# Two attention stages of a two-block transformer kernel: VectorE closes an older step's output before it normalises the current one, instead of after

## The chip, the cores and the metric

One Trainium2 chip, one of its cores. The metric is the device time of one execution of the whole program in microseconds (us), lower is better; the kernel before is timed three times and the median is its time.

## What is computed

Two transformer blocks run one after the other on 512 tokens of 1024 features, in fp32. The change touches both kinds of attention that run query block by query block:

```python
# first block: three attentions over the same queries, mixed by gates, and a banded one with a sink
pc  = masked_softmax(q @ kc.T, cmp_end <= t)            # 31 compressed keys
p_s = masked_softmax(q @ kg.T + bias, pos <= t)         # selected blocks (all of them at 512 tokens)
p_w = masked_softmax(q @ kw.T + bias, window)
o_a = g0 * (pc @ vc) + g1 * (p_s @ vg) + g2 * (p_w @ vw)
p   = exp(sc - m) / (sum(exp(sc - m)) + exp(sink - m))  # sink attention, window of 128
o_b = p @ vv
# second block, second layer: banded attention over 256 context keys and up to 384 latent keys, with a sink
p   = softmax([q @ kc.T, mask(q @ kb.T), sink])[..., :-1]
out = (p @ v) * silu(gate)
```

Around them lie the projections, a norm before and after each part, an MLP, a differential attention, and the modulation vectors of the second block.

## The kernel before

Everything is written by hand in engine programs; every order is the order of the code, and each engine works its own list in that order. Names in the text: a step is one pair of q heads of both kv groups (four heads, REP) against one set of keys for one block of 128 queries; a group is the run of steps that add into one PSUM bank, and its last step has `last` set.

Stage one (A1, in the span from about 131 to 331 us) has 32 steps, eight for each query block i: six of the gated attentions (key kinds 0, 1 and compressed, for two pairs of heads), then two of the sink attention. The groups end at steps 5 and 7 of each eight, so there are 8 groups. Keys per step are 128(i+1), 31, or 128 to 256. Stage two (A2, about 1576 to 1726 us) has 16 steps, two for each of 2 x 4 query blocks, with 512 or 640 keys; each odd step ends a group, so there are 8 groups again.

Both stages run through the same four programs, with A the stage's plan:

- `attn_pe` on TensorE. For step n it issues the scores of step n+2 (L488), waits for `A.p` (the weights of step n are normalised, L495), then for each block of 128 keys transposes the weights into PSUM (`turn`, L507) and multiplies the transposed block before it with V (`weigh`, L518). In stage two the scores of the heads 2 and 3 of step n+2 come after the second transpose, and each score waits for a free one of only two score slots (`A.slots`), which VectorE frees in `minima`. In stage one TensorE works on gate projections between `turn` and `weigh` (`gate_tiles`, L313 and L317, six matmuls a block).
- `attn_act` on ScalarE. For step n: four Exp (L571) and a small one, then the copies of the transposed blocks of step n-1 out of PSUM (`turned(n-1)`, L555), in stage one with the copy of a finished gate tile and the split of a weight unit between them (L775, L298), then `finished(n-2)`, which is the high part of the output, `o1h` or `x1h` (L662, L673).
- `attn_dve` on VectorE. For step n: `minima(n+1)` (bias or mask added and row minimum taken, L606), the wait for the Exps of step n, the sum and reciprocal (L630 or L632, L634, and the gate multiplication L637 where there is one), four scalings of the weights (L641), of which the last raises `A.p`; then `finished(n-2)` if that step ends a group.
- The VectorE half of `finished` is `fin1_dve` in stage one: wait for ScalarE's `o1h` of the group (`A.oh`), subtract it from PSUM into `o1l` (L667). In stage two it is `fin2_dve`: multiply PSUM by the output gate into `ot` (L681), wait for ScalarE's `x1h` (`A.k2`), subtract into `x1l` (L684).

There are three buffers of weights for a stage, so `minima(n+1)` also waits for the transposes of step n-2. `between_dve` does nothing in either stage.

Of the kernel before, what the change touches and what calls it, by code (L numbers as in the profile page):

```python
# [68 lines left out]
def build(nc, t, out):  # L69
# [3 lines left out]
    with ExitStack() as ctx:  # L73
# [193 lines left out]
        class Own:  # L267

            n = 0

        def done(ins):
            Own.n += 1
            ins.then_inc(v_self, 1)

        def settle(v):
            v.wait_ge(v_self, Own.n)
# [315 lines left out]
        def attn_dve(v, A):  # L592
            def finished(n):
                if A.steps[n]["last"]:
                    A.finish["dve"](v, A, n, A.grp[n])

            def minima(n):
                st = A.steps[n]
                c = (n % 2) * REP
                if n >= A.sbn:  # L600

                    v.wait_ge(A.t, A.blk[n - A.sbn + 1])
                for r in range(REP):
                    m = n * REP + r
                    v.wait_ge(A.s, m + 1)
                    nc.vector.tensor_tensor_reduce(  # L606
                        out=A.sb[n % A.sbn][:, r, 0:st["keys"]], in0=A.sbank(m)[:, st["off"]:st["off"] + st["keys"]],
                        in1=st["bias"](r), scale=1.0, scalar=3e38, op0=ALU.add, op1=ALU.min,
                        accum_out=negm[:, c + r:c + r + 1]).then_inc(A.m, 1)
                nm_ = negm[:, c:c + REP]  # L610
                if st["clamp"]:
                    v.wait_ge(A.m, (n + 1) * REP)
                    nc.vector.tensor_scalar(nm_, nm_, BIG / 10, None, ALU.min).then_inc(mfix[A], 1)
                if st["sink"] is not None:
                    v.wait_ge(A.m, (n + 1) * REP)
                    k = st["sink"]

                    done(nc.vector.tensor_tensor(two(nm_), two(nm_), k(nsinks), ALU.min))
                    settle(v)
                    nc.vector.tensor_tensor(two(esk[:, c:c + REP]), k(sinks), two(nm_), ALU.add).then_inc(mfix[A], 1)  # L620

            minima(0)
            for n, st in enumerate(A.steps):
                c = (n % 2) * REP
                if n + 1 < len(A.steps):
                    minima(n + 1)
                v.wait_ge(A.e, 5 * (n + 1))
                su = sums[:, c:c + REP]
                if st["sink"] is not None:
                    done(nc.vector.tensor_tensor(rs[:, c:c + REP], su, esk[:, c:c + REP], ALU.add))  # L630
                else:
                    done(nc.vector.tensor_scalar(rs[:, c:c + REP], su, 1e-30, None, ALU.max))  # L632
                settle(v)
                done(nc.vector.reciprocal(wgt[:, c:c + REP], rs[:, c:c + REP]))  # L634
                if st["gate"] is not None:
                    settle(v)
                    done(nc.vector.tensor_tensor(two(wgt[:, c:c + REP]), two(wgt[:, c:c + REP]), st["gate"], ALU.mult))  # L637
                settle(v)
                for r in range(REP):
                    buf = A.sb[n % A.sbn][:, r, 0:st["keys"]]  # L640
                    ins = nc.vector.tensor_scalar(buf, buf, wgt[:, c + r:c + r + 1], None, ALU.mult)  # L641
                ins.then_inc(A.p, 1)
                if n >= 2:
                    finished(n - 2)
                A.between_dve(v, n)
            finished(len(A.steps) - 2)
            finished(len(A.steps) - 1)


        def two(x):  # L650
            return x.rearrange("p (r h) -> p r h", h=2)
# [847 lines left out]
        def _(v):  # L1499
# [137 lines left out]
            begin_after(v, "prep")  # L1637
            v.wait_ge(strips_in, 512)
            attn_dve(v, A1)
            end_phase(v, "nsa")  # L1640
            begin_after(v, "nsa")
# [326 lines left out]
            end_phase(v, "bqkv")  # L1968
            begin_after(v, "bqkv")
            attn_dve(v, A2)  # L1970
            end_phase(v, "battn")
            begin_after(v, "battn")
# [122 lines left out]
```

## Time and profile before

| | us |
|---|---|
| median of 3 runs | 1785.84 (1785.78 to 1788.29) |
| the profiled execution | 1788.29, of which its span 1786.2 |
| TensorE busy | 1597.6 (89% of the span) |
| VectorE busy | 982.2 (55%) |
| ScalarE busy | 754.7 (42%) |
| GpSimd busy | 510.4 (29%) |

The mean granted TensorE clock of the span is 0.952. The profiled execution is the slowest of the three runs. The chain that ended last is 55% TensorE, 10% VectorE, 4% ScalarE and 4% issue. Each span is one profiled execution on the core; a busy share is the time in which an engine executes, and waits on semaphores are not counted in it. A timeline row gives start, duration, engine, source line, operation and operands, and in brackets the idle time of the engine before it with what released it; where rows merge several equal operations, the duration is that of all of them together.

### The profile page before, as it was taken

To read this page: it belongs to the slowest core of one execution; us is meant where nothing else is said; L and a number is where in the kernel's file an instruction comes from. 1 tells how busy PE (TensorE), PEld (TensorE's weight loads), DVE (VectorE), ACT (ScalarE), POOL (GpSimd) and SP (SyncE) were. 2 spreads that over 40 slices of the span, in tenths; PEclk is the share of its full clock that TensorE was granted. 3 is DMA by queue.
4 is the path that set the end of the run, shared out by engine and by line. 5 is a ranking of instruction groups with operands and counts; after the bars stand their busy time and mean duration, and the time that the engine had idled before them with its cause. 6 is when DMAs were issued, how large, how long until landed. Compare 5 with 4: busy or idle time off the path is not lost.

```text
span 1786.2 us, 22955 instructions
## 1 busy us (share of the span) xinstructions
PE 1597.6 (89%) x7920; PEld 1198.9 (67%) x7920; DVE 982.2 (55%) x2216; ACT 754.7 (42%) x1390; POOL 510.4 (29%) x218
## 2 busy tenths in 40 slices
PE   7999999888699999995599999999988789978887
PEld 6876666666478888884377777777766568744455
DVE  7146553363886767687744465444652375146633
ACT  6227675424432323233434355443543532246642
POOL 4542232334144444542021112111124323310002
PEclk9999999989799999998699999999999979989998
DMA  6841212442245555553011111111111112210001
GB/s 193 174 121 48 72 54 72 182 154 94 82 152 162 171 170 171 162 176 106 24 48 36 36 36 36 46 35 35 35 36 48 48 59 72 83 36 1 1 13 59
DMA packets 48386, 149.13 MB, mean 83 GB/s; under 512 B 5782, under 2 KB 9110, under 8 KB 48184
## 3 DMA queue, kind: packets, MB, share of 16 engines
q1 hardware_dynamic: 37368, 112.97, 20.7%
q10 hardware_dynamic: 10944, 35.20, 6.0%
q8 instruction: 43, 0.70, 0.2%
q14 instruction: 31, 0.25, 0.0%
HBM read 141.53 MB, written 6.62 MB: 83 GB/s over the span
## 4 chain that ended last, share of the span: by engine, by line
PE 55%; DVE 10%; issue 4%; ACT 4%; DVEq 0%; ACTq 0%
PE ps L313 29%; PE ps L317 14%; PE ps L1136 3%; PE ps L1172 2%; PE ps L488 2%; DVE b_sb L606 1%; PE ps L518 1%; PE ps L507 1%; DVE xn L1789 1%; PE ps L1148 1%; DVE x2l L1781 1%; DVE ropea L1808 1%; ACT b_sb L571 1%; DVE sqsum L361 1%; DVE b_sb L641 1%
## 5 line engine op out<-in xcount | busy, mean ns | idle before, releaser
L878 POOL TENSOR_TENSOR w_l<-raw,w_h 128x1024 fp32r<-128x1024 f32 (+1 forms) x190 | 475.2, 2502 | 1044.6 <-ACT w_h L298 1044.6
L298 ACT ACTIVATE w_h<-raw 128x1024 fp32r<-128x1024 f32 x190 | 200.9, 1058 | 446.3 <-PE ps L313 388.6
L313 PE MATMUL ps<-x2h,w_h 128*128 128x512 f32 (+1 forms) x816 | 247.7, 372 | 46.6 <-DVE x2l L1781 21.4
L313 PE MATMUL ps<-x1h,w_h 128*128 128x512 f32 x584 | 240.0, 411 | 30.9 <-POOL w_l L878 19.4
L313 PE MATMUL ps<-x1h,w_l 128*128 128x512 f32 x584 | 232.1, 398 | 0.0
L317 PE MATMUL ps<-x1l,w_h 128*128 128x512 f32 x584 | 231.8, 397 | 0.0
L313 PE MATMUL ps<-x2h,w_l 128*128 128x512 f32 (+1 forms) x816 | 231.8, 352 | 0.0
L317 PE MATMUL ps<-x2l,w_h 128*128 128x512 f32 (+1 forms) x816 | 230.8, 351 | 0.0
L313 PEld LDWEIGHTS ps<-x2h,w_h 128*128 128x128 f32 x816 | 132.4, 192 | 97.6 <-issue 58.4
L1741 DVE CUSTOM_DVE_ANT_0 terms<-mraw,crow 128x1024 f32<-128x1024 f32 x96 | 179.3, 1868 | 2.7 <-issue 0.3
L313 PEld LDWEIGHTS ps<-x1h,w_h 128*128 128x128 f32 x584 | 112.5, 193 | 59.0 <-issue 20.2
L313 PEld LDWEIGHTS ps<-x2h,w_l 128*128 128x128 f32 x816 | 132.1, 192 | 21.1
L317 PEld LDWEIGHTS ps<-x2l,w_h 128*128 128x128 f32 x816 | 132.0, 192 | 20.4
L313 PEld LDWEIGHTS ps<-x1h,w_l 128*128 128x128 f32 x584 | 112.3, 192 | 24.6
L317 PEld LDWEIGHTS ps<-x1l,w_h 128*128 128x128 f32 x584 | 112.8, 193 | 20.7
L1858 DVE CUSTOM_DVE_ANT_0 a_p<-ps,small 128x768 f32<-128x768 f32 (+1 forms) x96 | 71.3, 776 | 68.8 <-issue 68.8
L313 PE MATMUL ps<-m_h,w_h 128*128 128x512 f32 x256 | 101.3, 396 | 3.0 <-DVE m_l L1727 3.0
L317 PE MATMUL ps<-m_l,w_h 128*128 128x512 f32 x256 | 100.7, 393 | 0.0
L313 PE MATMUL ps<-m_h,w_l 128*128 128x512 f32 x256 | 100.5, 393 | 0.0
L1394 ACT ACTIVATE a_p<-a_p,small 128x768 f32<-128x768 f32 (+1 forms) x96 | 75.1, 785 | 23.5 <-DVE small L1858 23.5
L606 DVE CUSTOM_DVE_ANT_0 b_sb<-ps,bm 128x512 f32<-128x512 f32 (+1 forms) x64 | 45.9, 755 | 38.5 <-PE ps L488 38.4
L885 POOL TENSOR_TENSOR g_stage<-g_stage,rstd 128x512 f32<-128x512 f32 x16 | 20.5, 1280 | 146.4 <-ACT g_stage L775 146.4
(278 smaller groups left out, 2452.2 us busy)
## 6 DMA issues: line engine op xcount, KB each, us to landing
raw<-in_w_mlp SPq DMA_DIRECT2D x64, 512.0 KB, 3.5
mraw<-in_w_mod ACTq DMA_DIRECT2D x51, 512.0 KB, 3.9
raw<-in_w_a SPq DMA_DIRECT2D x32, 512.0 KB, 3.5
raw<-in_w_att SPq DMA_DIRECT2D x25, 512.0 KB, 12.0
raw<-in_w_b SPq DMA_DIRECT2D x20, 512.0 KB, 3.4
raw<-in_w_g SPq DMA_DIRECT2D x16, 512.0 KB, 3.5
raw<-in_w_ao SPq DMA_DIRECT2D x9, 512.0 KB, 3.5
gates<-g_stage ACTq DMA_DIRECT2D x16, 256.0 KB, 2.2
```

What stands on the lines that cost most here:

```text
L298: nc.scalar.activation(split(u)[0], raw[:, u % RAW], ACT.Copy).then_inc(w_hi, 1)
L313: mm = nc.tensor.matmul(o, w[:, k], xh(k), start=(first and k == k0 and wi == 0), stop=(last and k == k1 - 1 and wi == 1))
L317: mm = nc.tensor.matmul(o, w[:, k], xl(k), start=False, stop=False)
L488: mm = nc.tensor.matmul(A.sbank(m + h)[:, o:o + rhs.shape[-1]], st["q"](r + h), rhs, start=st["kstart"][c], stop=True, skip_group_check=True)
L606: nc.vector.tensor_tensor_reduce(out=A.sb[n % A.sbn][:, r, 0:st["keys"]], in0=A.sbank(m)[:, st["off"]:st["off"] + st["keys"]], in1=st["bia ...
L878: nc.gpsimd.tensor_tensor(l[:, ks], raw[:, u % RAW, ks], h[:, ks].bitcast(F32), ALU.subtract).then_inc(w_lo, 1)
L885: nc.gpsimd.tensor_tensor(g_stage[:, j % 3, :], g_stage[:, j % 3, :], rstd[:, 0:S], ALU.mult).then_inc(g_norm, 1)
L1136: mm = nc.tensor.matmul(pair(1 + 2 * m)[:, o:o + n], aq[ms, qt * P:(qt + 1) * P], ak[ms, key:key + n], start=True, stop=True)
L1172: mm = nc.tensor.matmul(ps[:, 6], a_v[:, b, :], a_pt[:, b, :], start=(b == 0), stop=(b == 5))
L1394: nc.scalar.activation(buf, buf, ACT.Exp, bias=negm[:, cc:cc + 1], scale=-1.0, accum_out=sums[:, cc:cc + 1]).then_inc(ha["e"], 1)
L1741: nc.vector.tensor_tensor_reduce(out=terms[:], in0=mraw[:, c % MRAW].rearrange("p k m -> p (k m)"), in1=crow[:, w, :], scale=0.5, scalar=0 ...
L1858: nc.vector.tensor_tensor_reduce(out=a_p[qt % 3][m][:, 0:n], in0=pair(1 + 2 * m)[:, 0:n], in1=zero.to_broadcast([P, n]), scale=1.0, scalar ...
```

## The change

Two lines move within the loop of `attn_dve`. The VectorE half of `finished(n-2)` is now issued after `minima(n+1)` and before the wait for the Exps of step n, where it was issued after the last scaling of step n. It is the same function with the same waits. Nothing changes on TensorE, ScalarE, GpSimd or the queues, and both stages use the function.

```diff
                 if n + 1 < len(A.steps):
                     minima(n + 1)
+                if n >= 2:
+                    finished(n - 2)
                 v.wait_ge(A.e, 5 * (n + 1))
...
                     ins = nc.vector.tensor_scalar(buf, buf, wgt[:, c + r:c + r + 1], None, ALU.mult)
                 ins.then_inc(A.p, 1)
-                if n >= 2:
-                    finished(n - 2)
                 A.between_dve(v, n)
             finished(len(A.steps) - 2)
             finished(len(A.steps) - 1)
```

## Rows read from the trace of the kernel before

**Rows 1.** Windows: busy us of each engine, granted clock, DMA share, GB/s.

```profile
131.00:331.00 200.00, 189.76 (x1128) 125.40 (x1127) 105.35 (x504) 135.62 (x403) 56.52 (x31) 0.99 0.18 60
1576.00:1726.00 150.00, 127.39 (x826) 69.44 (x824) 94.81 (x272) 94.79 (x224) 0.00 (x0) 0.93 0.02 5
1714.00:1718.00 4.00, 4.00 (x24) 2.02 (x20) 2.09 (x6) 1.74 (x4) 0.00 (x0) 0.66 0.00 0
```

**Rows 2.** Timeline of VectorE in stage one.

```profile
170.47 0.69 DVE L667 TENSOR_TENSOR o1l<-ps,o1h 128x512 fp32r<-128x512 f32 x1 [1.19 <-ACT o1h L662]
203.89 0.69 DVE L667 TENSOR_TENSOR o1l<-ps,o1h 128x512 fp32r<-128x512 f32 x1 [2.94 <-ACT o1h L662]
...
255.65 0.15 DVE L630 TENSOR_TENSOR small<-small 128x4 f32<-128x4 f32 x1
...
256.06 1.14 DVE L641 TENSOR_SCALAR sb<-sb,small 128x256 f32<-128x256 f32 x4
269.49 1.67 DVE L641 TENSOR_SCALAR sb<-sb,small 128x512 f32<-128x512 f32 x4
278.63 0.69 DVE L667 TENSOR_TENSOR o1l<-ps,o1h 128x512 fp32r<-128x512 f32 x1 [7.46 <-ACT o1h L662]
...
326.52 0.69 DVE L667 TENSOR_TENSOR o1l<-ps,o1h 128x512 fp32r<-128x512 f32 x1 [3.13 <-ACT o1h L662]
```

**Rows 3.** Timeline of TensorE in stage one, transposes alone.

```profile
171.69 0.65 PE L507 MATMUL ps<-ident,sb 128*128 128x128 f32 x4
204.23 0.66 PE L507 MATMUL ps<-ident,sb 128*128 128x128 f32 x4
207.01 0.66 PE L507 MATMUL ps<-ident,sb 128*128 128x128 f32 x4 [0.74 <-ACT pt L555]
279.39 0.66 PE L507 MATMUL ps<-ident,sb 128*128 128x128 f32 x4
325.36 0.66 PE L507 MATMUL ps<-ident,sb 128*128 128x128 f32 x4
```

**Rows 4.** Timeline of stage two around step 3, 640 keys.

```profile
1612.27 1.94 DVE L641 TENSOR_SCALAR b_sb<-b_sb,small 128x640 f32<-128x640 f32 x4
...
1613.48 0.60 ACT L555 ACTIVATE b_pt<-ps 128x512 f32<-128x512 f32 x1 [0.57 <-PE ps L507]
...
1614.85 0.63 ACT L673 ACTIVATE x1h<-ot 128x512 fp32r<-128x512 f32 x1 [0.77 <-DVE ot L681]
...
1615.51 0.69 DVE L684 TENSOR_TENSOR x1l<-ot,x1h 128x512 fp32r<-128x512 f32 x1 [0.70 <-ACT x1h L673]
...
1615.99 1.09 PE L507 MATMUL ps<-ident,b_sb 128*128 128x128 f32 x8
...
1616.20 0.82 DVE L606 CUSTOM_DVE_ANT_0 b_sb<-ps,bm 128x640 f32<-128x640 f32 x1
...
1617.84 1.35 PE L488 MATMUL ps<-b_k,b_q 64*128 64x256 f32 x8 [0.75 <-DVE small L606]
```

**Rows 5.** Timeline of stage two around steps 7 and 9, 512 keys.

```profile
1647.70 0.60 ACT L555 ACTIVATE b_pt<-ps 128x512 f32<-128x512 f32 x1 [0.57 <-PE ps L507]
...
1649.99 1.09 PE L507 MATMUL ps<-ident,b_sb 128*128 128x128 f32 x8
...
1650.97 0.68 DVE L606 CUSTOM_DVE_ANT_0 b_sb<-ps,bm 128x512 f32<-128x512 f32 x1
...
1652.33 1.13 PE L488 MATMUL ps<-b_k,b_q 64*128 64x256 f32 x8 [1.24 <-DVE small L606]
...
1669.45 1.35 PE L488 MATMUL ps<-b_k,b_q 64*128 64x256 f32 x8 [1.56 <-DVE small L606]
```

**Rows 6.** Timeline of stage two around step 15, the last.

```profile
1713.60 0.65 PE L518 MATMUL ps<-b_pt,b_v 128*64 128x256 f32 x4 [1.71 <-ACT b_pt L555]
...
1717.70 0.69 DVE L684 TENSOR_TENSOR x1l<-ot,x1h 128x512 fp32r<-128x512 f32 x1 [1.91 <-ACT x1h L673]
...
1718.35 1.22 PE L507 MATMUL ps<-ident,b_sb 128*128 128x128 f32 x8
```

## The prediction

> **What bounds the kernel now.** I read the windows of the two attention stages first. TensorE is busy 189.76 of 200 us in stage one, at a clock of 0.99, and 127.39 of 150 us in stage two, at 0.93 [rows 1]; VectorE is busy about half of the one and 63% of the other. So both are TensorE's stages, and a microsecond that TensorE stands still there is a microsecond of the kernel unless a later wait of TensorE's takes it up. VectorE has time to spare on average, so the count of its work decides nothing. What counts is when `A.p` of a step comes, against when TensorE starts that step's first transpose. So I then read the timelines: VectorE's around each L667 and L684, and TensorE's first L507 of the same step.
>
> The reader is to see the brackets of L667: VectorE sits idle 1.19, 2.94, 7.46 and 3.13 us ahead of `o1l`, each time for ScalarE's `o1h` [rows 2]. ScalarE comes to it only after the copies of `turned(n-1)`, and these wait for TensorE's transposes of step n-1. Before, these waits lie behind the scaling of step n, where `A.p` has been raised already: they cost VectorE's idle time alone.
>
> **The change, part by part.** No instruction is added or removed. Seven groups of each stage end at a step n-2 with n inside the loop (n = 7, 9, 15, 17, 23, 25, 31 in stage one; 3, 5, ..., 15 in stage two), and the eighth is closed behind the loop as before. So 14 closings move; at all other n nothing moves. At each, the scaling of step n now waits until ScalarE is through the copies of step n-1 and the output's high part. Behind it on VectorE stand the sum, the reciprocal, the scaling and `minima(n+2)`; TensorE waits for the scaling with its transposes, and for `minima(n+2)` with its scores in stage two. It is no deadlock: what ScalarE needs for `finished(n-2)` are `minima(n)`, the weights of n-1 and TensorE's transposes of n-1, all issued ahead of it.
>
> *Stage one.* `o1l` starts where it does now, since ScalarE's order doesn't change. From its start to `A.p` go 0.69 for `o1l`, 0.41 for sum and reciprocal (from 255.65 to 256.06), some 0.20 more where a gate is multiplied in, and the scaling: 1.14 for 256 keys, 1.67 for 512 [rows 2]. Against the first transpose [rows 3]:
> - n = 9: 170.47 + 0.69 + 0.61 + 1.14 = 172.91, needed at 171.69: 1.2 late.
> - n = 15: 203.89 + 0.69 + 0.41 + 1.14 = 206.13, needed at 204.23: 1.9 late. The next transpose, at 207.01, waits 0.74 for ScalarE already, which takes that much back: 1.2 left.
> - n = 25: 278.63 + 0.69 + 0.61 + 1.67 = 281.60, needed at 279.39: 2.2 late.
> - n = 31: 326.52 + 0.69 + 0.41 + 1.14 = 328.76, needed at 325.36: 3.4 late. Here ScalarE copies a gate tile and splits a weight unit before it comes to `o1h`.
> - n = 7, 17 and 23, worked in the same way: 0.1 to 0.3 each, 0.5 together.
>
> TensorE's idle time in the stage is 200 less 189.76, 10.2 us in all, in short waits that hang on its own transposes, so I let no more of it be taken up. Stage one: 1.2 + 1.2 + 2.2 + 3.4 + 0.5 = 8.5 us.
>
> *Stage two.* Here the closing was late for another reason: `ot` stood behind the scaling. Now `ot` is ready early, and `x1h` comes right behind the last copy of step n-1, sooner than before. Take n = 3 [rows 4]: the last copy ends at 1613.48 + 0.60 = 1614.08, `x1l` starts 0.66 later (1615.51 less 1614.85) at 1614.74, and after 0.69, 0.41 and 1.94 the weights are there at 1617.78. Operations of one engine start about 0.1 before the listed end of the one ahead, three times on the way, so 1617.5. The transposes were at 1615.99: 1.5 late. But those are followed by the scores, which waited 0.75 for `minima(5)`; that began at 1616.20 and begins now at 1617.5, so the scores move by 1.3, and of that 0.15 hides under the copy that the next product waited for. n = 3 costs 1.15. Steps 5, 11 and 13 have the same shape and give 1.3, 1.15 and 1.35: 5.0 together.
>
> With 512 keys [rows 5], n = 7: 1647.70 + 0.60 + 0.66 + 0.69 + 0.41 + 1.67 less 0.3 is 1651.4. Transposes move from 1649.99 by 1.4, but the scores at 1652.33 had waited 1.24 for a `minima` that began at 1650.97 and now begins at 1651.4, and a copy that the product behind them waited for has a further 0.3: 0.15 is left. n = 9, with its wait of 1.56, gives nothing. What the old order lost behind the closing, the new one loses ahead of it.
>
> n = 15 [rows 6]: `x1l` starts at 1717.70 as before, as ScalarE is in its last copies until then; the weights come at 1717.70 + 0.69 + 0.41 + 1.67 = 1720.47, against the transposes at 1718.35: 2.1, of which I take 2.0. Stage two: 5.0 + 0.15 + 2.0 = 7.1 us.
>
> *The clock.* After TensorE's wait of 1.71 at 1713.60 the granted clock of 1714 to 1718 is 0.66 [rows 1, 6], so part of it was at 1.2 instead of 2.4 GHz: (1 - 0.66) x 4 = 1.4 us of full-speed work lost. After the wait of 1.56 before 1669.45 [rows 5] no such fall follows. So the new waits lie on both sides of what the trace shows: four are longer than the one with the fall (1.9, 2.2 and 3.4 in stage one, 2.1 at n = 15), one is 1.2, and six are of 1.4 to 1.8 and at the edge. Bounds: 0 for none, 11 x 1.4 = 15 for all of these eleven. I take five, 7 us: the four, and one of the six, nearest to the row of 1.56.
>
> The Trainium skill, "TensorE: Matmul & The Clock Gate" (A second HAM failure mode: psum-queue depth-cycling) says that a TensorE that pauses briefly and often between groups of matmuls swings between its two clock levels, and loses its throughput in that. By that rule the clock term would be near its upper bound, 15 us; by the rows, where a wait of 1.56 brought none, about half of that. That is rival C below.
>
> The sum is 8.5 + 7.1 + 7 = 22.6 us on the profiled execution's 1788.29. That one lies 2.45 above the median of the runs, 1785.84, so I forecast 1785.84 + 22.6 = 1808 as the median.
>
> **Rivals.**
> - A, no change: TensorE's waits are elsewhere later and swallow the delays, as n = 7 and 9 of stage two show. For it: 10.2 and 22.6 us of idle time in the two stages [rows 1]. Against it: the delays of stage one are measured against first transposes that start without a wait before, all four [rows 3]. Time 1786. It decides if each delay meets a wait as long as itself in the step behind it.
> - B, faster: in stage two `x1h` comes earlier by 0.77 us (the bracket of L673, rows 4), so ScalarE's Exps and copies behind it come earlier, and TensorE's waits for copies shrink: seven times 0.77 is 5.4, so 1780. It decides if TensorE's first transpose had 1.5 us or more of slack beyond the scaling in each of these steps; it has 1615.99 less 1614.21 = 1.8, but the delay of the scaling is over 3 [rows 4].
> - C, the clock falls at every new wait, 15 instead of 7 us: 1785.84 + 8.5 + 7.1 + 15 = 1816.
> - D, partly absorbed: no fall of the clock beyond one or two, and a third of the waits taken up: 10 + 2 = 12, so 1798.
>
> **How the numbers follow.** Chances: the forecast (1803 to 1812) 0.48, C (above 1812) 0.22, D (1792 to 1803) 0.23, A 0.04, B 0.03. The range that leaves out A, B and the ends of C and D is 1797 to 1819. About 0.2%, 3.6 us, is what a measurement of this kernel can tell from no change. Faster 0.03, same 0.04, slower 0.93.
>
> **What would show it.** In the profile after: L667 and L684 ahead of L630 or L632 of a step, and the waits "for L641" of L507 growing from nothing to about 1.2, 1.9, 2.2 and 3.4 in stage one and about 1.5 to 2 seven times in stage two; stage one about 8 to 13 us longer, stage two about 7 to 13, all else equal; the granted clock of both stages lower. I am wrong if the stages don't grow, if the growth lies in other waits than L507's, or if the clock stays as it is.

## The result, and the profile after

| | us |
|---|---|
| before, median of 4 runs | 1785.82 (1785.78 to 1788.29) |
| after, median of 4 runs | 1816.87 (1814.4 to 1818.96) |
| ratio | 1.017, 95% interval 1.0152 to 1.0187 |
| the profiled execution before, its span | 1788.29, 1786.2 |
| the profiled execution after, its span | 1816.35, 1814.4 |

The kernel after is 31 us slower by the medians and 28 us by the two profiled executions. I had forecast 1808 with a range of 1797 to 1819: the time is in the range, but above the band of the forecast itself (1803 to 1812) and in that of rival C. The forecast had 22.6 us where 28 were lost in the profile. Rival C, the nearest to the time, puts the whole excess on the clock, where the runs below put 5.8 us of it on VectorE operations that were held up beside GpSimd.

The stages by windows, from the start of the first `o1l` to the last in stage one, and from the first `minima` to the last `x1l` in stage two; first before, then after. The first number after the window is its length, the one behind the busy times the granted clock.

```profile
160.00:330.90 170.90, 164.06 (x961) 107.99 (x958) 84.78 (x372) 115.06 (x318) 50.76 (x28) 1.00 0.18 62
1576.30:1725.00 148.70, 127.20 (x824) 69.44 (x824) 94.12 (x271) 94.79 (x224) 0.00 (x0) 0.93 0.02 5
```

```profile
159.40:352.60 193.20, 173.09 (x963) 114.81 (x962) 90.07 (x378) 115.86 (x321) 50.67 (x28) 0.95 0.16 55
1596.60:1753.80 157.20, 128.81 (x824) 70.68 (x824) 93.88 (x271) 95.05 (x224) 0.00 (x0) 0.93 0.01 4
```

Stage one is longer by 21.7 (its last `o1l` starts at 352.6 instead of 330.9; the first one now starts 0.6 sooner), stage two by 8.5. Between them 1.4 us come back, as stage two starts 20.3 later, and 0.6 behind stage two: 28.2, the difference of the spans. I had 8.5 for stage one, 7.1 for stage two, and 7 for the clock in both. So in this execution stage two came out as forecast, and the excess is in stage one.

TensorE's waits for the weights, in its timeline after. They answer to the transposes of [rows 3, 4, 5 and 6], which had no such wait:

```profile
173.01 0.66 PE L507 MATMUL ps<-ident,sb 128*128 128x128 f32 x4 [1.14 <-DVE sb L643]
208.88 0.66 PE L507 MATMUL ps<-ident,sb 128*128 128x128 f32 x4 [3.26 <-DVE sb L643]
225.97 0.66 PE L507 MATMUL ps<-ident,sb 128*128 128x128 f32 x4 [1.21 <-DVE sb L643]
289.60 1.11 PE L507 MATMUL ps<-ident,sb 128*128 128x128 f32 x4 [3.56 <-DVE sb L643]
344.56 1.12 PE L507 MATMUL ps<-ident,sb 128*128 128x128 f32 x4 [4.73 <-DVE sb L643]
...
1637.93 0.76 PE L507 MATMUL ps<-ident,b_sb 128*128 128x128 f32 x5 [1.58 <-DVE b_sb L643]
1657.01 1.28 PE L507 MATMUL ps<-ident,b_sb 128*128 128x128 f32 x5 [1.79 <-DVE b_sb L643]
...
1746.27 1.11 PE L507 MATMUL ps<-ident,b_sb 128*128 128x128 f32 x4 [2.59 <-DVE b_sb L643]
```

In stage two the seven waits are 1.58, 1.79, 1.53, 1.31, 1.58, 1.79 and 2.59, near the 1.4 to 2.1 of the forecast. In stage one those at n = 9, 15, 17, 25 and 31 are 1.14, 3.26, 1.21, 3.56 and 4.73 against 1.2, 1.9, 0.3, 2.2 and 3.4: the first fits, and the four others are each about 1.3 too long (0.9 at n = 17). They have something in common that the first has not. It is to be seen in VectorE's and GpSimd's timelines around n = 15 and n = 25 after:

```profile
205.06 2.35 POOL L878 TENSOR_TENSOR w_l<-raw,w_h 128x1024 fp32r<-128x1024 f32 x1
205.21 0.69 DVE L667 TENSOR_TENSOR o1l<-ps,o1h 128x512 fp32r<-128x512 f32 x1 [4.41 <-ACT o1h L662]
205.82 1.61 DVE L632 TENSOR_TENSOR small<-small 128x4 f32<-128x4 f32 x1
207.47 0.18 DVE L636 RECIPROCAL small<-small 128x4 f32<-128x4 f32 x1
207.68 1.14 DVE L643 TENSOR_SCALAR sb<-sb,small 128x256 f32<-128x256 f32 x4
...
285.05 2.34 POOL L878 TENSOR_TENSOR w_l<-raw,w_h 128x1024 fp32r<-128x1024 f32 x1
285.21 0.69 DVE L667 TENSOR_TENSOR o1l<-ps,o1h 128x512 fp32r<-128x512 f32 x1 [10.06 <-ACT o1h L662]
285.82 1.60 DVE L634 TENSOR_SCALAR small<-small 128x4 f32<-128x4 f32 x1
```

The small operation on 128x4 elements at n = 15 (the sum behind the reciprocal) took 1.61 us, where it took 0.15 before [rows 2, the L630 row], and it ended at 207.43, as GpSimd's subtraction ended at 207.41 (205.06 + 2.35). The subtraction makes the low half of a weight unit; ScalarE's split of that unit (L298) releases it, and at these steps ScalarE does that split right ahead of `o1h` (at n = 17 one copy stands between them). So GpSimd starts while ScalarE makes `o1h`, and VectorE comes to its small operations in the middle of the 2.4 us. The `o1l` operation, which has PSUM and one SBUF tensor as inputs, isn't held up (0.69). The explanation that the runs below test first is called theory P in them, the port theory: the two engines share a port to SBUF, and a VectorE operation that needs it stands still until GpSimd's subtraction is over.

### The profile page after: what moved, and what is told of

The parts are those of the page before. It is cut to its first block, busy times and chain, and to the rows that moved or that the text cites. A ratio compares the mean times of both kernels' runs of the same rounds, so it can differ in the third digit from the quotient of the medians.

```text
span 1814.4 us, 22955 instructions
## 1 busy us (share of the span) xinstructions
PE 1605.4 (88%) x7920; PEld 1205.4 (66%) x7920; DVE 982.9 (54%) x2216; ACT 755.1 (42%) x1390; POOL 510.1 (28%) x218
## 4 chain that ended last, share of the span: by engine, by line
PE 56%; DVE 10%; issue 4%; ACT 3%; DVEq 0%; ACTq 0%
PE ps L313 29%; PE ps L317 14%; PE ps L1136 3%; PE ps L1172 2%; PE ps L488 2%; PE ps L507 2%; PE ps L518 2%; DVE b_sb L606 1%; DVE xn L1789 1%; PE ps L1148 1%; DVE x2l L1781 1%; DVE ropea L1808 1%; DVE sqsum L361 1%; DVE b_sb L643 1%; ACT a_q L1359 0%
## 5 line engine op out<-in xcount | busy, mean ns | idle before, releaser
L298 ACT ACTIVATE w_h<-raw 128x1024 fp32r<-128x1024 f32 x190 | 200.9, 1058 | 446.8 <-PE ps L313 394.1
```

What stands on the lines that cost most here:

```text
L298: nc.scalar.activation(split(u)[0], raw[:, u % RAW], ACT.Copy).then_inc(w_hi, 1)
```

## The experiments

For each of them the kernel before was run again on the same chip (three chips in all), 1786.6 to 1787.4 us by its medians of 9 to 17 runs. A run's median is given with its ratio to those.

**Each stage alone.** In `attn_dve`; this is the edit for stage one alone, and for stage two alone A2 stands in A1's place:

```diff
-                if n >= 2:
+                if n >= 2 and A is A1:
                     finished(n - 2)
                 v.wait_ge(A.e, 5 * (n + 1))
...
                 ins.then_inc(A.p, 1)
+                if n >= 2 and A is not A1:
+                    finished(n - 2)
```

> The new order in stage one alone, the old one in stage two. Theory P (late weights, a locked port of VectorE's and a lower clock, each stage for itself): all of stage one's loss is here, 21.6 us from the start of the stage to its last o1l, of which the profile after gave 1.4 back before stage two: +20 us, 1806. Rival (the two stages' losses come of each other, or the excess over my 8.5 + 4 us is chance of one execution): about +12, 1798.

Measured: 1805.8 us, ratio 1.0104 (1.0088 to 1.0119), +18.5. Stage one is 190.5 us long in its profile, against 193.2 in the kernel after, with the same three long waits (3.25, 3.56 and 4.73); behind the first of them the clock stayed up this time.

> The new order in stage two alone. Theory P: the loss of that stage in the profile after, 8.5 us less 0.6 given back behind it: +8, 1794; the seven waits ahead of the first transposes are those of the kernel after, 1.3 to 1.8 and one of 2.6. Rival (the stage pays for what stage one left behind): +3 or less, 1789.

Measured: 1797.9 us, ratio 1.0063 (1.0047 to 1.0079), +10.6. The waits are 1.58, 1.79, 1.53, 1.31, 1.58, 1.79 and 2.59, those of the kernel after to a hundredth. The two add up to 29, the loss of both together: each stage loses for itself, and two thirds of it in stage one. Both rivals fall. But +10.6 is more than the 8 that I expected, and the window of stage two in this run shows why: it is 162.2 us long at a granted clock of 0.90, where the kernel after has 157.2 at 0.93 with the same waits.

```profile
1573.30:1735.50 162.20, 133.35 (x824) 71.61 (x824) 93.93 (x271) 94.78 (x224) 0.00 (x0) 0.90 0.01 4
```

In this run the clock was at its lower level, 1.2 GHz, at or behind five of the seven waits (steps 3, 5, 11, 13 and 15), in the profile after at two (5 and 15). Two windows of the profile after, behind its two waits of 1.79, at steps 5 and 13:

```profile
1657.20:1660.40 3.20, 3.20 (x16) 2.52 (x15) 0.97 (x4) 1.19 (x2) 0.00 (x0) 0.50 0.03 8
1730.00:1733.00 3.00, 2.87 (x21) 1.87 (x22) 1.78 (x7) 1.08 (x2) 0.00 (x0) 1.00 0.00 0
```

The same wait brought a fall of the clock once and none the other time.

**Without GpSimd's subtraction in stage one.** The same edit on the kernel after and on the kernel before:

```diff
-                low(U_G + j + 2)
+                g.wait_ge(w_hi, U_G + j + 3)
+                h, l = split(U_G + j + 2)
+                nc.gpsimd.tensor_tensor(l[:, 0, 0:1], raw[:, (U_G + j + 2) % RAW, 0, 0:1], h[:, 0, 0:1].bitcast(F32),
+                                        ALU.subtract).then_inc(w_lo, 1)
```

> The kernel after, in which GpSimd's subtraction for the low half of the weights (2.4 us each) is cut to one column for the gate units of stage one and the two units behind them, so the low halves there are stale. Theory P: VectorE's first small operation behind o1l took 1.61, 1.16, 1.60 and 1.59 us at n = 15, 17, 25 and 31, where it takes 0.16 elsewhere, because GpSimd's subtraction holds a port that it needs. Without it all four take 0.16, TensorE's waits there fall from 3.3, 1.2, 3.6 and 4.7 to 1.8, 0.2, 2.1 and 3.3, and the time falls by 5 to 8 us, to 1809 to 1812. Rival (the small operation waits for its semaphore or for the write of o1l, nothing of GpSimd's): the four durations and the time stay, 1816.

Measured: 1804.8 us (six runs, 1800.85 to 1812.47), ratio 1.0103 (1.0082 to 1.0124), 12 us less than the kernel after, where I expected 5 to 8. VectorE around n = 15, and TensorE's waits at n = 9, 15, 17, 25 and 31, in the timeline of this run, and the window of its stage one:

```profile
205.96 0.19 POOL L888 TENSOR_TENSOR w_l<-raw,w_h 128x1 fp32r<-128x1 f32 x1
206.11 0.69 DVE L667 TENSOR_TENSOR o1l<-ps,o1h 128x512 fp32r<-128x512 f32 x1 [4.41 <-ACT o1h L662]
206.72 0.15 DVE L632 TENSOR_TENSOR small<-small 128x4 f32<-128x4 f32 x1
...
174.29 0.66 PE L507 MATMUL ps<-ident,sb 128*128 128x128 f32 x4 [1.15 <-DVE sb L643]
208.32 0.66 PE L507 MATMUL ps<-ident,sb 128*128 128x128 f32 x4 [1.80 <-DVE sb L643]
222.94 0.66 PE L507 MATMUL ps<-ident,sb 128*128 128x128 f32 x4 [0.21 <-DVE sb L643]
285.12 0.72 PE L507 MATMUL ps<-ident,sb 128*128 128x128 f32 x4 [2.11 <-DVE sb L643]
336.02 0.66 PE L507 MATMUL ps<-ident,sb 128*128 128x128 f32 x4 [3.29 <-DVE sb L643]
...
160.70:343.20 182.50, 168.10 (x963) 110.80 (x962) 81.50 (x378) 115.73 (x320) 20.14 (x28) 0.98 0.17 58
```

The small operation is back at 0.15, and the waits are 1.15, 1.80, 0.21, 2.11 and 3.29: the forecast's 1.2, 1.9, 0.3, 2.2 and 3.4, each to about a tenth. The rival (the wait belongs to a semaphore or to `o1l`) falls. The waits are 5.3 us shorter in sum and the stage 10.7, as its clock is higher too, 0.98 instead of 0.95.

> The kernel before with the same cut on GpSimd, as the base for the run above. Theory P: the old order has its small operations away from GpSimd's subtraction except twice (1.95 us at 150.6, 0.57 at 167.1), so it gains 2 us at most, 1784 to 1786. Rival (GpSimd's work slows the whole stage): it gains as much as the kernel after, 5 us or more.

Measured: 1784.2 us, ratio 0.9986 (0.9976 to 0.9996), 3 us less. The expectation names two operations of the old order that the subtraction held. Its trace has five: the three others took 0.55 at 179.4, 1.06 at 242.0 and 2.28 at 266.3. So the old order meets the subtraction too, and all of that costs it 3 us (0.7 to 4.3). What the change costs without the subtraction is 1804.8 less 1784.2, 20.6 us, where it cost 31 with it: 10 us hang on the port, 5.3 of them as longer waits, the rest as the lower clock that follows longer waits.

**The clock.** First fill:

```diff
             st = A.steps[n]
+            x = A.blk[n]
+            if x:
+                pe.wait_ge(A.te, x)
+            for _ in range(FILL[A is A2].get(n, 0)):
+                nc.tensor.matmul(ps[:, 4 + x % A.tb, 0:P], ident[:], ident[:], start=True, stop=True)
             pe.wait_ge(A.p, n + 1)
```

> The kernel after, with 8 to 32 transpose-like matmuls of the identity on TensorE ahead of its wait for the weights, at the steps 9, 15, 17, 25, 31 of stage one and at the seven of stage two, so many that they fill the wait and hardly more; they write a bank that is overwritten next. Theory P: the waits stay paid, but the granted clock doesn't fall behind them: the 20.5 us at the lower level in stage one and the extra 3.4 in stage two go, about 8 + 2 us: 1807. Rival (the extra busy time comes from elsewhere, or fillers cost what they save): 1816 or more, with the low stretches gone or not.

Measured: 1814.5 us, ratio 1.0156 (1.0142 to 1.017). Against theory P as it was put, but not against the mechanism: a filler turned out to be two matmuls of 0.11 us, and the row of 22 of them (44 matmuls) is 5.18 us long where the wait was 3.3. In the profile of this run the transposes of n = 15, 25 and 31 are late by 5.0, 5.6 and 7.2 against the kernel before, where they are late by 3.3, 3.8 and 4.8 in the kernel after. So this run decides nothing between the two, and the fill was fitted (for n = 9, 15, 17, 25, 31: 5, 14, 6, 16, 21; in stage two 6, 7 or 10):

> As the fill before, with fewer fillers (5 to 21 in stage one, 6 to 10 in stage two), since each takes 0.22 us there and the waits were overrun by about 7 us in stage one and 5 in stage two. Theory P: the waits are as in the kernel after, the low stretches behind them are gone, and the stages are shorter by what those cost in the kernel after, 6.5 us in stage one and 1 to 2 in stage two: 1808 to 1810. Rival (filling a wait costs what it saves): 1815 or more as before.

Measured: 1805.0 us (four runs, 1802.73 to 1809.55), ratio 1.0099 (1.0084 to 1.0115): 12 us less than the kernel after by the medians, 6.8 by the spans of the profiled executions (1807.6 against 1814.4), where the two stages by themselves are 10.5 shorter. Now the transposes are late by 1.3, 3.35, 1.4, 3.8 and 4.8, as after, and the windows of stage one and stage two in this run, and then of stage one in the run with both edits, are

```profile
160.50:345.80 185.30, 178.79 (x1087) 122.49 (x1086) 90.12 (x377) 115.87 (x321) 50.70 (x28) 1.00 0.17 58
1591.60:1746.20 154.60, 137.84 (x926) 80.55 (x926) 93.89 (x271) 94.83 (x224) 0.00 (x0) 0.95 0.01 4
```

```profile
160.60:340.10 179.50, 173.10 (x1037) 116.88 (x1036) 81.48 (x378) 115.72 (x320) 20.11 (x28) 1.00 0.17 59
```

With TensorE kept at work in its waits the granted clock of the stage is 1.00 instead of 0.95, and the stage is 7.9 us shorter (185.3 against 193.2), though it waits as long and does more. Stage two is 2.6 us shorter than in the profile after, and 7.6 shorter than in that of stage two alone. The rival falls. By the rows of the waits shown above one sees the same thing: behind the waits of 3.56 and 4.73 four transposes took 1.11 and 1.12 us instead of 0.66.

**Both away.**

> The kernel after with GpSimd's subtraction cut in stage one as in the earlier run, and with fillers fitted to the waits that are left (1.3, 1.9, 2.2, 3.4 in stage one). Neither the port nor the clock is left, so what stands against the kernel before with the same cut (1784.2) should be the late weights alone, 8.9 us less the 0.9 taken back in stage one and 7.6 in stage two: 1784 + 16 = 1800. Rival (something else is in the change's loss): 1804 or more.

Measured: 1799.2 us, ratio 1.0071 (1.0056 to 1.0086), 15 us more than the kernel before with the same cut; the expectation was 16. By the windows it is 8.9 us in stage one (179.5 against 170.6) and 6.1 in stage two (154.7 against 148.6), 15.0 together. No fourth cause is needed. In stage two the fill also takes away the fall of the clock at step 15 that the kernel before has itself (0.66 in [rows 1]), so 6.1 is a little less than the late weights alone.

**The split later on ScalarE.** `gate_out` notes the unit, and ScalarE splits it behind `finished`:

```diff
-                split_high(act, U_G + j + 2)
+                A1.late.append(U_G + j + 2)
...
                 if n >= 2:
                     finished(n - 2)
+                A.splits(act)
```

> The kernel after, with ScalarE's split of a weight unit in stage one (1.05 us, which releases GpSimd's 2.4 us subtraction) put behind the o1h of the same round. o1h comes 1.0 earlier at steps 15, 25 and 31, and GpSimd starts as VectorE comes to its scaling. If VectorE's scaling needs the locked port too (theory P in full): the small operation is short again, but the scaling takes some 2 us longer, TensorE's waits there stay at about 3.3, 3.6 and 4.7 or 0.5 less, and the time stays near 1816. If only the small operation is hit: waits of 0.8, 1.1 and 2.3, time 1816.9 - 8 = 1809 or less.

Measured: 1813.6 us, ratio 1.0149 (1.0129 to 1.0169). TensorE's waits are 2.98, 2.12, 3.34 and 4.47 at n = 15, 17, 25 and 31, against 3.26, 1.21, 3.56 and 4.73 in the kernel after. VectorE and GpSimd at n = 15 and 25:

```profile
206.55 0.69 DVE L674 TENSOR_TENSOR o1l<-ps,o1h 128x512 fp32r<-128x512 f32 x1 [3.47 <-ACT o1h L669]
207.44 0.18 DVE L643 RECIPROCAL small<-small 128x4 f32<-128x4 f32 x1
207.54 2.35 POOL L885 TENSOR_TENSOR w_l<-raw,w_h 128x1024 fp32r<-128x1024 f32 x1 [0.15 <-ACT w_h L298]
207.65 3.17 DVE L650 TENSOR_SCALAR sb<-sb,small 128x256 f32<-128x256 f32 x4
...
288.10 2.34 POOL L885 TENSOR_TENSOR w_l<-raw,w_h 128x1024 fp32r<-128x1024 f32 x1 [0.15 <-ACT w_h L298]
288.22 2.24 DVE L646 TENSOR_TENSOR small<-small,gate 128x4 f32<-128x4 f32 x1
290.50 1.67 DVE L650 TENSOR_SCALAR sb<-sb,small 128x512 f32<-128x512 f32 x4
```

`o1h` came a microsecond sooner, and the scaling paid it back: 3.17 us instead of 1.14 at n = 15. At n = 25 it was the gate multiplication on 128x4 elements ahead of the scaling that was held, 2.24 us instead of 0.17, and the scaling started when the subtraction had ended; n = 17 is alike, and its wait grew. So the scaling is held as the small operations are, and theory P holds for it too. Moving the split by a microsecond mends nothing while VectorE's operations stay within the 2.4 us of the subtraction.

**The part of the change that waits for nothing.** On the kernel before, in stage two alone, `fin2_dve` is cut in two: `ot` (no wait for ScalarE's present round) goes ahead of the scaling, `x1l` stays behind it:

```diff
                     minima(n + 1)
+                if n >= 2 and A is A2 and A.steps[n - 2]["last"]:
+                    fin2_dve(v, A, n - 2, A.grp[n - 2], "out")
...
                 ins.then_inc(A.p, 1)
-                if n >= 2:
+                if n >= 2 and A is A1:
                     finished(n - 2)
+                if n >= 2 and A is A2 and A.steps[n - 2]["last"]:
+                    fin2_dve(v, A, n - 2, A.grp[n - 2], "low")
```

> The kernel before with a part of the change alone: in stage two VectorE's ot (which waits for nothing of ScalarE's current round) goes ahead of the scaling, x1l stays behind it; stage one is as before. Theory P: x1h comes 0.77 earlier, minima of step n+2 some 0.65 earlier; TensorE's waits of 1.25 and 1.56 at steps 7 and 9 shrink by that, the others by 0.15 at most as they hang on TensorE's own scores: 2 to 2.5 us faster than the kernel before, 1785. Rival B of the prediction (each earlier x1h is worth its 0.77): 5 us, 1782. Rival (the scaling's 0.7 delay is felt): 5 us slower.

Measured: 1784.0 us (11 runs), ratio 0.9981 (0.9972 to 0.999): 2.6 us faster than the kernel before, the fastest here that computes everything. Stage two is 145.4 us long in its profile, against 148.7. The waits of TensorE's scores at steps 7 and 9, 1.24 and 1.56 in [rows 5], are

```profile
1648.21 1.13 PE L488 MATMUL ps<-b_k,b_q 64*128 64x256 f32 x8 [0.49 <-DVE small L606]
...
1664.20 1.35 PE L488 MATMUL ps<-b_k,b_q 64*128 64x256 f32 x8 [0.81 <-DVE small L606]
```

shorter by 0.75 each, as theory P has it.

## Why the prediction was right or wrong

- *What bounds the stages, and where the delay enters*: right. The loss is in both stages alone, as waits of the first transposes for the last scaling, in front of a TensorE that had no slack there.
- *Stage one, 8.5 us of late weights*: the working was right, and it was not all. With the fill and without the subtraction the stage is 179.5 us against 170.6 for the kernel before with the same cut (159.9 to 330.5): 8.9, of which 0.6 is that the first `o1l` comes sooner among the steps around it, so 8.3; the shifts of the first transposes, step by step, add up to 8.4. **The step that failed** is "from its start to `A.p` go 0.69 for `o1l`, 0.41 for sum and reciprocal ... and the scaling". I took the durations from a place where GpSimd was idle, and moved the operations to where it is not, without reading GpSimd's timeline. It would have shown both the place and the price: in the trace of the kernel before the subtraction starts 0.16 us ahead of the `o1l` of n = 15 (203.89 in [rows 2]), and further on it holds an operation on 128x4 elements for 2.28 us.

```profile
203.73 2.40 POOL L878 TENSOR_TENSOR w_l<-raw,w_h 128x1024 fp32r<-128x1024 f32 x1
...
266.15 2.39 POOL L878 TENSOR_TENSOR w_l<-raw,w_h 128x1024 fp32r<-128x1024 f32 x1
266.29 2.28 DVE L613 TENSOR_SCALAR small<-small 128x4 f32<-128x4 f32 x1
```

  The four steps at which ScalarE splits a weight unit just before `o1h` cost 5.3 us more of waiting and 5.8 in the length of the stage (185.3 against 179.5). I had named that split at n = 31 and had not asked what it sets off. The Trainium skill, "SBUF — State Buffer" (SBUF: two separate sides) has the rule that bears on it: VectorE and GpSimd share one pair of SBUF ports, taken exclusively for a whole instruction by whichever comes first; a VectorE operation wants it in a two-port mode, or with two SBUF inputs if the GpSimd operation reads SBUF. The rows agree: 1.61 for 0.15 with two SBUF inputs, and 0.69 unchanged for `o1l`, which reads PSUM and SBUF. The scaling (3.17 for 1.14) and the small operation at n = 25 (1.60) read one SBUF tensor each; no row shows which mode they run in. The runs show which operations are held and until when; that a port holds them is the page's reading.
- *Stage two, 7.1 us*: right in size and in its parts. The stage is 8.5 longer in the profile after. Step by step against the kernel before, by the starts of the same matmuls in both traces, the steps 3 and 11 leave 1.05 each, 5 and 13 leave 1.3, 7 leaves 0.1, 9 takes 0.1 back, and 15 leaves 2.5: 7.1 in all. The other 1.4 are at step 5, behind whose wait the clock fell; 13, which has the same shape and no fall, is without them. That the scores' old waits would take back most of the delay at steps 7 and 9 is seen in the shift at step 7: +1.6 at the transposes, then -1.1 at the scores and -0.4 at the product behind them.
- *The clock, 7 us for five falls*: near in size for both stages together, but the number is in part luck, as it differs from one execution to the next. Stage one lost 7.9 us to it in the profile after (193.2 against 185.3), and 5.2 in that of stage one alone (190.5). Stage two is 2.6 us longer than with the fill in the profile after, 7.6 in that of stage two alone, and about 1 of either is the fall at step 15 that the kernel before has itself (an estimate: the step waits 2.59, and its transposes come only 1.6 later for it than in the kernel before). The waits that I had forecast stand in the run without the subtraction: 3.0 in stage one (182.5 against 179.5), where I had put three falls, 4.2, and 5.6 in stage two (160.3 against 154.7). I had also said that the granted clock of both stages would be lower. In stage two it is 0.93 in the profile after, as before, and 0.90 in that of stage two alone.
- *Rival C* (a fall at every wait, 15 us; the Trainium skill's rule of brief, frequent pauses, as cited in the prediction): the time is near its 1816, but by another way, as 5.8 us are the port's. Its falls are neither the rule here nor excluded. In stage one the waits of 1.14 and 1.21 brought none, and the one of 3.26 at n = 15 brought one in the profile after, while the one of 3.25 in that of stage one alone brought none. In stage two one of the six waits of 1.3 to 1.8 brought one in the profile after, and four of the same six in that of stage two alone. What decides between them is open.
- *Rival B* (each earlier `x1h` worth 0.77): the part of it that is real is the last run, 2.6 us of the 5.4, and it is to be had only without the delay of the scaling. *Rivals A and D* fall: what was taken back is the 0.9 at n = 15 and the two steps of stage two that the sum held already.
- The medians differ by 31 us and the profiles by 28: 2.5 of the 3 are that the profiled execution before was the slowest of its runs.

The sum for stage one, now by runs: 8.3 late weights + 5.8 port + 7.9 clock, less 0.3 that the cut itself gives the kernel before, 21.7. With 7.1 + 1.4 in stage two and the 2.0 that come back behind the stages it is 28.2, the difference of the spans. Each term of stage one is the difference of two runs in a chain, so they add up of themselves; what tests them is that the 8.3 was forecast as 8.5.

## What to carry to other kernels

A wait that costs its own engine nothing, behind the signal that others need, is no slack to be tidied away: before you move it ahead of that signal, count what becomes late behind it and for whom, with the time of its releaser from the trace. When operations move, their durations move to another neighbourhood: read what the other engines do in the new place, above all GpSimd beside VectorE, and what the same releaser sets off at that moment. An operation that is held beside another engine's stands in the profile as a long one and not as idle time, so it is found by comparing equal small operations (0.15 against 1.61) and not among the waits. And a function with several parts needn't be moved whole: the part that waits for nothing was worth moving, the part that waits was not.

## What was not expected of the hardware

- VectorE's operation on 128x4 elements took 1.16 to 1.61 us instead of 0.15 to 0.17 while GpSimd's 128x1024 subtraction ran, and ended as that did (up to 2.28 in the kernel before); four scalings of 128x256 took 3.17 instead of 1.14. An operation from PSUM and SBUF beside it kept its 0.69.
- In stage one the lower clock cost 7.9 and 5.2 us in two profiles in which three waits were 3.3 to 4.7 us long, and 3.0 in one in which they were 1.8 to 3.3. The same waits of 1.58 and 1.79 in stage two were followed by a fall of the clock in some executions and not in others. Keeping TensorE at work in the same waits brought the stage's granted clock from 0.95 to 1.00.
- Runs of one kernel spread more once TensorE has such waits: 11.6 us over six runs without the subtraction, against 2.5 over the first four of before, and up to 7 in its later ones. The spread goes with the clock: of those six, the two slowest (1810.0 and 1812.5 us) had a mean granted clock of 0.949 and 0.946, the two fastest (1800.9 and 1801.1) 0.952. No run tests which causes which.
